# Moving the second copies of the high keys behind the exponential, and packing the half tile of dilated values into one stationary block

### Which function is being tuned?

```python
h = rmsnorm(x)
qA, kA, vA, qB, kB, vB, gate = split(h @ w_in)          # 1024 x 1024 by 1024 x 3080
A = dilated_attention(qA, kA, vA)                        # windows 128, 512, 2048; dilations 1, 4, 16
B = forgetting_attention(qB, kB, vB, log_sigmoid(gate + b_forget))
x = x + concat(A, B) @ w_out
x = x + cross_attention(rmsnorm(x), rmsnorm(mem))
x = x + square(relu(rmsnorm(x) @ w_up)) @ w_down
return rmsnorm(x)
```

### Which lines change?

First, the event "K" writes rows 0 to 63 only. Rows 64 to 127 are written by a new event, "K twice", which stands behind the exponential and the high values of the same unit and ahead of its high probabilities. Second, the first group of the dilated values computes only tokens 64 to 127 of tile 2: a stationary block `half_hT` holds their low parts in its columns 0 to 63 and their high parts in columns 64 to 127, and each slice is multiplied by the high and by the low weights, 16 matmuls in all. Rows 0 to 63 of the result are added to rows 64 to 127 by a copy on ACT and an addition and a scaling on DVE; GpSimd sets the values of the unused tokens to zero. The block is made by a copy on ACT and a subtraction on DVE in the event "split" of tile 2. Third, the copy that empties value group 7 comes ahead of the sums of squares of the memory tiles.

```diff
 def evacuated_by_act(g):
-    return g < G_GATE or G_Q <= g < G_K or G_XQ <= g < G_XO or g >= G_UP
+    return g < G_GATE and g != G_VA or G_Q <= g < G_K or G_XQ <= g < G_XO or g >= G_UP
...
-    ev += [("x", 6), ("x", 7), ("w", 4), ("w", 5), ("copy", 6), ("w", 6), ("w", 7), ("x", 8), ("x", 9), ("copy", 7)]
+    ev += [("x", 6), ("x", 7), ("w", 4), ("w", 5), ("copy", 6), ("w", 6), ("w", 7), ("copy", 7), ("x", 8), ("x", 9)]
...
-    ev += [("copy", G_Q), ("copy", G_Q + 1), ("w", U_K + 1), ("qT",), ("Ks", 0), ("K", 0)]
-    return ev + [("Ks", 1), ("K", 1), ("Ks", 2)]
+    ev += [("copy", G_Q), ("copy", G_Q + 1), ("w", U_K + 1), ("qT",), ("Ks", 0), ("K", 0), ("K twice", 0)]
+    return ev + [("Ks", 1), ("K", 1), ("K twice", 1), ("Ks", 2)]
...
         ev.append(("v", u))
+        if u + 2 < 2 * PAIRS:
+            ev.append(("K twice", u + 2))
...
+    half_hT = at("half_hT", [P, KT, P], f32r, 108)
...
-            for i in range(DIL_BLOCKS):
-                token_units(G_VA + i, hT_hi, hT_lo, tile(DIL_TILE + i), units_of("v_dil", 0, 4), range(4), i == 0, i == DIL_BLOCKS - 1)
+            def half_tile(units):
+                pe.wait_ge(half_lo, 1)
+                pe.wait_ge(*g_free(G_VA))
+                for n, pair in zip(units, range(4)):
+                    pe.wait_ge(*lo_ready(n))
+                    for kk in range(2):
+                        k, cs = 2 * pair + kk, slice(kk * HALF, (kk + 1) * HALF)
+                        for part, w in enumerate(part_hi(n)):
+                            mm = nc.tensor.matmul(bank(G_VA)[:], half_hT[:, k, :], w[:, cs], start=(k == part == 0),
+                                                  stop=(k == KT - 1 and part == 1))
+                mm.then_inc(g_done, 1)
+
+            half_tile(units_of("v_dil", 0, 4))
+            for i in range(1, DIL_BLOCKS):
+                token_units(G_VA + i, hT_hi, hT_lo, tile(DIL_TILE + i), units_of("v_dil", 0, 4), range(4), False, i == DIL_BLOCKS - 1)
...
                     act.wait_ge(n_scaled, i + 1)
+                    if i == DIL_TILE:
+                        copy(half_hT[:, :, HEAD:P], xT[i % 3][:, :, HEAD:P], half_hi)
                     copy(hT_hi[:, :, cs], xT[i % 3][:], n_hi)
...
+                    if i == G_VA:
+                        copy(v_dil[HEAD:P, 0, :], bank(i)[0:HEAD, :], half_low)
+                        continue
...
-                    for rows, done in ((slice(0, HEAD), k_hi), (slice(HEAD, P), k_twice)):
-                        for h in range(2):
-                            src = k_scaled[i % 2][h * HEAD:(h + 1) * HEAD, 0:tok.stop - tok.start]
-                            e = nc.scalar.activation(k_hh[a][h][rows, cols], src, ACT.Copy)
-                        e.then_inc(done, 1)
+                    for h in range(2):
+                        src = k_scaled[i % 2][h * HEAD:(h + 1) * HEAD, 0:tok.stop - tok.start]
+                        e = nc.scalar.activation(k_hh[a][h][0:HEAD, cols], src, ACT.Copy)
+                    e.then_inc(k_hi, 1)
+                elif kind == "K twice":
+                    a, (tok, cols) = i // 2 % 2, chunk_of(i)
+                    for h in range(2):
+                        src = k_scaled[i % 2][h * HEAD:(h + 1) * HEAD, 0:tok.stop - tok.start]
+                        e = nc.scalar.activation(k_hh[a][h][HEAD:P, cols], src, ACT.Copy)
+                    e.then_inc(k_twice, 1)
...
+            nc.gpsimd.memset(v_dil[0:HEAD, 0, :], 0.0).then_inc(v_zeroed, 1)
...
+                    if i == DIL_TILE:
+                        dve.wait_ge(half_hi, 1)
+                        low(half_hT[:, :, 0:HEAD], xT[i % 3][:, :, HEAD:P], half_hT[:, :, HEAD:P], half_lo)
...
+                elif kind == "copy" and i == G_VA:
+                    dve.wait_ge(v_zeroed, 1)
+                    dve.wait_ge(half_low, 1)
+                    half = v_dil[HEAD:P, 0, :]
+                    nc.vector.tensor_tensor(half, bank(i)[HEAD:P, :], half, ALU.add).then_inc(g_out_dve, 1)
+                    dve.wait_ge(g_out_dve, 1)
+                    nc.vector.tensor_scalar(half, half, rstd[HEAD:P, DIL_TILE:DIL_TILE + 1], None, ALU.mult).then_inc(half_sum, 1)
```

More of the change, by code:

```diff
@@ L376, in hybrid_layer @@
         m_scaled, mT_hi_done, mT_lo_done = sem("m_scaled"), sem("mT_hi_done"), sem("mT_lo_done")
+        v_zeroed, half_hi, half_lo = sem("v_zeroed"), sem("half_hi"), sem("half_lo")
+        half_low, half_sum = sem("half_low"), sem("half_sum")
         n_log, n_rough, n_var, eps_set = sem("n_log"), sem("n_rough"), sem("n_var"), sem("eps_set")
@@ L1052, in _ @@
                         act.wait_ge(cum_stored, 64)
+                    if i == HEADS // 2:
+                        act.wait_ge(half_sum, 1)
                     copy(v_hl[:, 0:n, 0:HEAD], v[:, :, i % 8 * HEAD:(i % 8 + 1) * HEAD], v_hi)
@@ L1262, in _ @@
                 elif kind == "forget":
-                    dve.wait_ge(g_out_dve, 2)
+                    dve.wait_ge(g_out_dve, 3)
                     nc.vector.tensor_scalar(gate_z[:], gate_z[:], b_col[:], -1.0, ALU.add, ALU.mult).then_inc(forget_dve, 1)
```

### What did one profiled run look like?

How to read it: one execution, slowest core, us unless ns; L and a number is a source line. 1 busy time by engine, 2 the same in 40 slices (tenths; PEclk the granted TensorE clock), 3 DMA queues, 4 the chain that set the end, 5 groups by cost and what they waited for, 6 DMA issues and landing times.

```text
span 446.9 us, 5694 instructions; the slowest of 8 cores (434.9 to 446.9 us)
## 1 busy us (share of the span) xinstructions
PE 414.8 (93%) x2106; PEld 353.6 (79%) x2106; DVE 297.6 (67%) x407; ACT 283.2 (63%) x420; POOL 98.0 (22%) x47
## 2 busy tenths in 40 slices
PE   5999999999999999998889999899989999999684
PEld 5788888887777888998879997688867888887463
DVE  2777270046767776788769767755388899975863
ACT  3586481156577676778676654775566998776922
POOL 0100000005305220222000123340242555533420
PEclk9799999999999999999999999899998999999969
DMA  7899783023271101110137999999878999999501
GB/s 192 285 246 245 252 233 90 1 37 104 55 228 52 47 6 48 50 47 3 49 110 212 271 270 290 278 335 316 298 226 282 307 312 319 333 315 339 224 1 47
DMA packets 48803, 82.20 MB, mean 184 GB/s; under 512 B 4040, under 2 KB 20632, under 8 KB 48632
## 3 DMA queue, kind: packets, MB, share of 16 engines
q1 hardware_dynamic: 48648, 81.77, 59.9%
q0 software_dynamic: 128, 0.07, 0.1%
HBM read 81.23 MB, written 0.89 MB: 184 GB/s over the span
## 4 chain that ended last, share of the span: by engine, by line
PE 59%; DVE 13%; DMA 13%; ACT 8%; issue 5%; SPq 1%; POOL 1%; DVEq 0%; ACTq 0%
PE psG L642 14%; DVE w_lo L1189 9%; PE psG L550 6%; PE psG L551 6%; PE psG L552 6%; DMA raw<-in_w_xq 4%; DMA raw<-in_w_up 4%; PE psS L665 3%; ACT w_hi L939 3%; PE psO L895 3%; DMA xT<-in_xT 3%; PE psO L676 2%; ACT k_hh L1037 2%; ACT S L1045 2%; PE psO L726 1%
## 5 line engine op out<-in xcount | busy, mean ns | idle before, releaser
L1189 DVE TENSOR_TENSOR w_lo<-raw,w_hi 128x1024 fp32r<-128x1024 f32 (+1 forms) x95 | 135.6, 1462 | 62.5 <-ACT w_hi L939 62.2
L1157 POOL TENSOR_TENSOR w_lo<-raw,w_hi 128x1024 fp32r<-128x1024 f32 (+1 forms) x35 | 90.8, 2594 | 323.5 <-ACT w_hi L939 323.4
L939 ACT ACTIVATE w_hi<-raw 128x1024 fp32r<-128x1024 f32 (+1 forms) x129 | 131.4, 1047 | 38.0 <-DMA raw<-in_w_in 12.1
L1037 ACT ACTIVATE k_hh<-k_scaled 64x512 fp32r<-64x512 f32 (+1 forms) x64 | 36.1, 564 | 24.4 <-DVE k_scaled L1308 23.6
L642 PE MATMUL psG<-hT_hi,w_hi 128*128 128x512 f32 (+1 forms) x128 | 46.9, 367 | 0.9 <-ACT q_rows L939 0.8
L642 PE MATMUL psG<-hT_hi,w_lo 128*128 128x512 f32 (+1 forms) x128 | 45.7, 357 | 0.0
L642 PE MATMUL psG<-hT_lo,w_hi 128*128 128x512 f32 (+1 forms) x128 | 45.6, 357 | 0.0
L550 PE MATMUL psG<-w_hi,hT_hi 128*128 128x512 f32 x112 | 43.7, 390 | 0.3 <-DVE gate_z L1261 0.3
L551 PE MATMUL psG<-w_lo,hT_hi 128*128 128x512 f32 x112 | 43.6, 389 | 0.0
L552 PE MATMUL psG<-w_hi,hT_lo 128*128 128x512 f32 x112 | 43.6, 389 | 0.0
L642 PEld LDWEIGHTS psG<-hT_hi,w_hi 128*128 128x128 f32 x128 | 24.1, 188 | 3.6 <-ACT q_rows L939 1.3
(11 more groups left out here) (193 smaller groups left out, 832.8 us busy)
## 6 DMA issues: line engine op xcount, KB each, us to landing
raw<-in_w_up SPq DMA_DIRECT2D x32, 512.0 KB, 8.9
raw<-in_w_down SPq DMA_DIRECT2D x32, 512.0 KB, 11.6
raw<-in_w_in SPq DMA_DIRECT2D x24, 512.0 KB, 6.2
xT<-in_xT SPq DMA_DIRECT2D x8, 512.0 KB, 8.1
x_nat<-in_x SPq DMA_DIRECT2D x8, 512.0 KB, 8.0
raw<-in_w_xk SPq DMA_DIRECT2D x8, 512.0 KB, 7.2
raw<-in_w_out SPq DMA_DIRECT2D x8, 512.0 KB, 11.2
raw<-in_w_xv SPq DMA_DIRECT2D x8, 512.0 KB, 15.4
```

What stands on the lines that cost most here:

```text
L939: nc.scalar.activation(dst, src, ACT.Copy, scale=scale).then_inc(done, 1)
L1037: e = nc.scalar.activation(k_hh[a][h][rows, cols], src, ACT.Copy)
L1157: nc.gpsimd.tensor_tensor(lo[:, cs], raws[raw_place(n)][:, cs], hi[:, cs].bitcast(f32), ALU.subtract).then_inc(lo_pool, 1)
L1189: nc.vector.tensor_tensor(dst, src, hi.bitcast(f32), ALU.subtract).then_inc(done, 1)
```

### What were the times without the change?

| | |
|---|---|
| time, median of 2 runs | 478.94 us (474.62 to 483.26) |
| profiled execution: its own time, and its span on the slowest core | 448.82 us, 446.9 us |
| spans of the eight cores in it | 434.9 to 446.9 us, granted clock 0.976 to 0.991 |
| busy share of the span | PE 93%, weight load 79%, DVE 67%, ACT 63%, GpSimd 22% |
| matmuls | 2,106 |
| HBM read | 81.23 MB, 184 GB/s over the span |
| chain that ended last, by engine | PE 59%, DVE 13%, DMA 13%, ACT 8%, issue 5% |

### Did it help?

The kernel now needs 1.3% less time.

The kernel with the change takes 442.44 us (median of 11 runs) beside 449.10 us before (median of 10 runs, the two of the first table among them). The ratio is 0.9869 with a 95% interval of 0.9839 to 0.9900: 5.9 us saved, 4.5 to 7.2 by the interval. Three of the ten runs before, both of the first table among them, and two of the eleven with the change, which show a granted clock down to 0.81 on some cores, lie 5% or more above the rest; the ratio leaves them out, so its 5.9 us are less than the 6.7 us between the medians. Six of the other seven runs of before lie between 446 and 450 us, as the profiled execution with its 448.82 us had done.

The account below looks back on a forecast made before the run. TensorE was taken to bound the value stage and forgetting units, the ACT and DVE loop the dilated units; 1.2 + 0.5 + 2.0 = 3.7 us off the timed median of 478.9 us gave 475.2 us, between 464 and 482.

Parts of the forecast that it names:

- The time itself: Whole kernel: 3.7 us off the timed median of 478.9 us gives 475.2 us, between 464 and 482.
- Forgetting units: Attention units with TensorE busy 38.05 of 39 us: moving copies on ACT wins at most about 0.5 us.
- Long dilated loops: Dilated attention units, ACT and DVE form the loop: 0.55 us less per loop, three or four units, 2.0 us.
- Half tile: Value stage, TensorE the limit: 8 of 24 matmuls dropped, 1.7 us, less 0.5 us at tile 2, net 1.2 us.
- Later weight loads are released by the end of attention and move along: Behind the attention units: later weight loads should move along with the end of attention; no size of its own.
- The way to slower: Second copies delay the probabilities, value products wait in 14 units, 1.0 to 1.3 us each, some 15 us: 494 us.

Follow-up runs that it names:

- copies alone: The kernel before with only the second key copies moved behind the exponential, values as before: 445.01 us beside 449.07 on the second chip, ratio 0.9933.
- half tile alone: The change with the moved copies put back, keeping the half tile and the earlier copy of value group 7: 447.88 us beside 449.07, ratio 0.9987.

### Why was the prediction right in kind, too small in size, and wrong in its time?

The main cause: the second copies of the high keys no longer stand ahead of the exponential, so TensorE's transposes of the probabilities wait 1.4 us for it where they had waited 6.4 us. With the moved copies alone the stretch from the first gate scaling to the last exponential takes 140.1 us where it had taken 144.2, and with the half tile alone 144.3. The kernel got 5.9 us faster (ratio 0.9869; medians 449.1 and 442.4 us).

The stages, as medians of the eight cores in us, from the traces (the start of the first named event to the start of the next; the two parts are from the runs on the second chip). The marks between the units are the key scalings on DVE, the last event of units 0 to 12, since the exponential itself, up to unit 13, now starts about 1 us earlier against the work around it only because the copies no longer stand ahead of it:

| stretch | before | with the change | copies alone | half tile alone |
|---|---|---|---|---|
| last matmul of value tile 1 to spreading of the row scales | 65.70 | 65.03 | 65.89 | 64.71 |
| first gate scaling to the key scaling that ends unit 8 | 101.37 | 99.43 | 99.75 | 101.39 |
| that to the key scaling that ends unit 12 | 29.10 | 27.17 | 27.18 | 29.10 |
| that to the exponential of unit 15 | 13.77 | 13.20 | 13.20 | 13.77 |
| exponential of unit 15 to the first transposes of the cross attention | 30.90 | 30.90 | 30.89 | 30.89 |

The four gains add to 5.1 us, within the interval of the timed one. Behind the last row the stretches differ by 7 to 9 us from core to core in one run, too much to put tenths of a us there.

- *The time itself, 475.2 us between 464 and 482: wrong.* The step that failed is the base. The forecast of 3.7 us off was laid on the median of two runs, 478.94 us, though the profiled execution beside them took 448.82 us and every term had been read from it; the kernel before, at 449.1 us in the full set of runs, already lies below the 464 us. With 448.82 as its base the same sum gives about 445 us; 442.44 were measured.
- *Forgetting units, at most 0.5 us because TensorE is busy 38.05 of 39 us: the term that failed in size.* From the gate scaling to the key scaling that ends unit 7, the last forgetting one, the change saves 1.5 us, and to that of unit 8 1.9 us. Of that, 0.5 us are reached at the end of unit 4, where the window that was read ends (134 to 173 us), so there the bound held; units 5 to 8, which were not read, give the rest. The 0.95 us of idle time in the window are nearly all one wait for the exponential of unit 0; the next wait, for that of unit 5, came behind the window. In the kernel before:

```profile
134.89 1.09 PE L665 MATMUL psS<-ident,S 128*128 128x128 f32 x8 [0.95 <-ACT S L1045]
...
177.64 1.09 PE L665 MATMUL psS<-ident,S 128*128 128x128 f32 x8 [0.68 <-ACT S L1045]
```

On core 0, unit 0 went from 8.50 to 7.53 us (0.75 us came back in unit 1, in which TensorE waits for low weights from GpSimd), units 2 to 4 from 8.50 to 8.42, units 5 to 8 from 27.35 to 26.05 together. Busy also hid part of it: before, the first transpose started 0.14 to 0.51 us after the instruction ahead of it in units 2 to 4 and 6 to 9, and 0.11 us after it with the change, and of that only 0.24 us, in unit 9, shows as idle time. The Trainium skill, Perfetto Trace Analysis, Identifying the Most-Contended Engine, warns that matmul busy time is not a good measure of how close a kernel is to roofline. This trace agrees: units 2 to 4 had no wait for the exponential to show, and each still became 0.08 us shorter.
- *Long dilated loops, 0.55 us each for three or four units, 2.0 us: right in mechanism, and near in size partly by luck.* The argument was that 1.02 us of copies leave the path to the exponential but stand ahead of the probabilities, where ACT idled 0.55 us, so that only that much can be won. Measured from key scaling to key scaling: 0.3 to 0.4 us for units 9 to 11 (7.55 to 7.16 us in unit 10), less than the 0.55 us, and 0.9 us for unit 12, 1.9 us together. The 0.6 us behind unit 12 were not in the sum. With the copies put behind the probabilities, the 0.55 us of idle time came back and a loop took 7.68 us though the exponential was as early; with hardly any second copies made it took 6.5 us.
- *Half tile, 1.7 us of matmuls less 0.5 us at tile 2, net 1.2 us: about half of it came, with one term missing.* Eight matmuls at 0.227 us from start to start are 1.8 us, and the two cores that waited nowhere else took 64.1 and 64.2 us for the stage where the median had been 65.7. The median won 0.7 us (1.0 us with the half tile alone), because the other six cores took 64.9 to 65.5 us: there the half tile waits for the low parts of its weights (0.9 us on the slowest core) and, on some cores, for its bank. That sixteen matmuls use up the weights faster than twenty-four is the likely reason; no run shows it by itself. Tile 2 started 0.3 us later, less than the 0.5 us charged: 0.5 us from matmul to matmul there instead of 0.23.
- *Later weight loads are released by the end of attention and move along: right as far as the marks reach.* The stretch from the last exponential to the cross attention is 30.90 us before and after.
- *The way to slower, second copies that hold up the value products in all 14 units, 494 us: it did not come.* One value product waits longer than before, by 0.1 us, in the long loops none. With the copies put behind the probabilities the units took 4.0 us more than with the change, but by other waits: there no value product waits, while TensorE waits 1.5 us for low weights from GpSimd and 1.4 us for the sums that the folds read.

What stays open: the timed ratios of the two parts (0.9933 and 0.9987) leave 0.5% of the 1.3% to the width of their intervals; no run timed the change and both parts on one chip.

### What carries over to other kernels?

When work is moved on an engine that runs its list in order, ask which idle slot takes it in: here 1.02 us moved, the slot was 0.55 us, and 0.39 us came out where that engine's list closes the loop, while TensorE's wait of 0.68 us for the exponential of unit 5 went away whole. Read the limit from the length of every repeated unit, from one start to the same start, lay the window over all of the units that the bound is meant for, and measure stages between marks that the change does not itself move. Take the base of a forecast from the same execution as its terms, and be wary of two runs that lie 6 to 8% above the profiled one.

### What did the runs show of the hardware?

An ACT copy of 64 partitions takes as long as one of 128 partitions with as many columns: 0.63 us for 64x512 beside 0.61 us for 128x512 in the kernel before. Writing the keys a second time into the other 64 rows therefore costs ACT as much as a copy over all rows would, and the kernel without most second copies still found 1.9 us in them. The granted clock of TensorE differed between two chips in these runs: on one its mean was 0.91 to 0.94 in every run and the kernel before took 456.4 us, on the other it was 0.98 and the kernel before took 449.1 us.
